# Experts' products from fp16 halves, with the weights split beside the projection

## The chip, the cores and the metric

The kernel runs on one core of one Trainium2 chip. The metric is device time in microseconds, the median of several runs. Engines are named as the profile does: PE is TensorE's matmuls and PEld its weight loads, DVE is VectorE, ACT is ScalarE, POOL is GpSimd, SP is SyncE, which here only issues DMAs. A q behind a name (SPq, ACTq) is that engine's sequencer.

## What is computed

One step of a one-layer encoder on 4096 + 128 tokens of width 1024, everything given in float32:

```python
def block(x, ...):
    mix, states = mixer(rmsnorm(x, ln1_g), ...)      # h @ w_in, causal conv, RG-LRU and gated DeltaNet, @ w_out
    x = x + mix
    x = x + hier_moe(rmsnorm(x, ln2_g), ...)         # top-1 group of 4, top-2 of its 8 experts, softmax weights
    return x, states
# an expert, for every block of 128 token rows that chose it (D_EXPERT = 256):
return (jax.nn.silu(xblk @ w1[e]) * (xblk @ w3[e])) @ w2[e]
```

There are 32 experts. `w1` and `w3` side by side are 1024 x 512, `w2` is 256 x 1024, so an expert has 3 MB in float32. The products must keep float32-like accuracy: a plain fp16 product is not enough, three products of fp16 halves (high x high, low x high, high x low) are what the projection already uses.

## The kernel before

Four phases follow each other, each a block of one program per engine, synchronised by semaphores.

**Projection** (`project_phase`, lines 112 to 574). Tokens are taken in 8 groups of 512 columns and one of 128. For each group PE transposes the normalised rows (T0 to T7, line 287), ACT makes the high half of the transposed rows in fp16 (line 363) and DVE the low half (line 482). Then a written order, `sequence()` (line 100), is walked by PE, ACT and DVE alike: 24 chunks of 128 output columns, kinds Y and X (LRU), Q (12 chunks of q, k, v) and Z. A chunk is 24 fp16 matmuls (line 300): 8 k-steps times three half products, in one of three PSUM banks. For an X or Q chunk ACT copies PSUM to `win` (line 384) and DVE does the causal convolution: a tensor_scalar (line 509) and three scalar_tensor_tensor (line 513). S is ACT's silu of a Q chunk and its store to memory, N the norm of the next group's rows (ACT, then POOL line 260 and 263, then DVE line 468), B the small product for beta and the gate (DVE lines 550 to 556), G and R the recurrence. ACT waits in `S` for DVE's convolution of the chunk before, so ACT is at most one Q chunk ahead of DVE, and PE at most three PSUM banks ahead of ACT. PE starts a group's chunks only when DVE has made all 8 low halves of the rows. In group 0 the weights `w_in` are loaded by SP (line 229) and split into halves as well; from group 1 on SP loads only the next group's rows (line 210). POOL has two tiny instructions per group.

**Mix** (`mix_phase`, from line 603): 33 tiles of 128 tokens through the DeltaNet, the output projection, the router and the expert lists. The change touches only its start.

**Experts** (`experts_phase`, lines 1657 to 1868). 98 blocks of 128 rows. The written order `EXPERTS` (line 1641) is software-pipelined over three stages: T (gather the rows, 8 transposes, copies to SBUF), M (up: 8 float32 matmuls of 512 columns, line 1778; silu; multiply), O (2 transposes; down: 4 float32 matmuls of 512 columns, line 1796; copies; store). Each float32 matmul of 512 columns stands in the trace as two records. In one turn PE does up of block b+1, the transposes of b and b+2, and down of b. Expert weights are double-buffered: SP waits for the last down product of expert e (`following`, line 1725), loads expert e+2 into its place with two DMAs (line 1654), adds one load of 512 KB for the last phase (line 1733), and tells PE when they have landed (line 1719). Since up of the next block is issued before down of this one, the buffer is free only after the next expert's first up product.

**Combine** (`combine_phase`, line 1872): gathers, weighted sum, final norm, store.

Of the kernel before, what the change touches and what calls it, by code (L numbers as in the profile page):

```python
# [21 lines left out]
P = 128  # L22
# [4 lines left out]
GT = 4  # L27
# [25 lines left out]
W13, W2 = KD * 2 * FE, (FE // P) * D  # L53

# [45 lines left out]
def sequence():  # L100

    out = [("Y", 0), ("X", 0), ("Y", 1), ("X", 1), ("G", 0), ("Y", 2), ("X", 2), ("R", 0), ("G", 1), ("Y", 3), ("X", 3),
           ("O", 0), ("R", 1), ("G", 2), ("Q", 0), ("O", 1), ("R", 2), ("G", 3), ("Q", 1), ("S", 0), ("O", 2), ("R", 3),
           ("Q", 2), ("S", 1), ("O", 3)]
    for m in range(3, QC):
        out += [("Q", m), ("S", m - 1)] + [("N", 0)] * (m == 6) + [("B", 0)] * (m == 9)
    return out + [("Z", 0), ("S", QC - 1), ("Z", 1), ("Z", 2), ("Z", 3)]


def project_phase(nc, T, gb, const, cols):
# [6 lines left out]
    with ExitStack() as ctx:  # L119
# [8 lines left out]
        stage = sb("stage", [P, 2, KD, P])  # L128
# [38 lines left out]
        ident = const[:, MATS.index("ident"), :]  # L167
# [32 lines left out]
        carries_ready = sem("carries_ready")  # L200
        table_out = sem("table_out")
# [4 lines left out]
        def _(sp):  # L206
# [6 lines left out]
            sp.dma_start(const[:, :, :], T["mats"]).then_inc(setup_in, 16)  # L213
# [3 lines left out]
            for n, (c, w) in enumerate(wblocks):  # L217
# [11 lines left out]
                sp.dma_start(stage[:, n % 2, :, 0:w], T["w_in"][:, :, c:c + w]).then_inc(weights_in[n % 2], 16)  # L229
            with sp.Fori(2, groups) as g:  # L230
                load(g, GT)
            load(groups, 1)

# [17 lines left out]
        def _(pool):  # L251
# [13 lines left out]
            with pool.Fori(0, groups) as g:  # L265
                group(g, GT)
            group(groups, 1)
# [71 lines left out]
        def _(act):  # L339
# [12 lines left out]
            def split(n):  # L352
# [3 lines left out]
                nc.scalar.activation(w_hi[:, :, c:c + w], stage[:, n % 2, :, 0:w], ACT.Copy, scale=W_SCALE  # L356
# [103 lines left out]
        def _(dve):  # L460
# [10 lines left out]
            def split(n):  # L471
# [3 lines left out]
                nc.vector.scalar_tensor_tensor(w_lo[:, :, c:c + w], stage[:, n % 2, :, 0:w], W_SCALE,  # L475
                                               w_hi[:, :, c:c + w], ALU.mult, ALU.subtract).then_inc(w_split, 1)

            def group(g, nt, stream, following, first=False):
# [6 lines left out]
                for kind, m in seq:  # L485
                    if first and block_of.get((kind, m), len(wblocks)) + 2 < len(wblocks):
                        split(block_of[kind, m] + 2)
                    if kind == "N" and following:
                        norm(g + 1, following)
                    elif kind in "XQ":  # L490
# [76 lines left out]
            with dve.Fori(1, groups - 1) as g:  # L567
                group(g, GT, False, GT)
            group(groups - 1, GT, False, 1)
# [33 lines left out]
def mix_phase(nc, T, gb, const, cols, eid, rank, wts, base, start, tabs):  # L603
    NT, NB = tiles(), blocks()
    H = HEADS
    with ExitStack() as ctx:
# [119 lines left out]
        weights_in = sem("mix_weights_in")  # L726
        w_out_in = [sem(f"w_out_in{n}") for n in range(4)]
# [105 lines left out]
        def _(sp):  # L833
# [82 lines left out]
            for f in range(len(pre)):  # L916
# [32 lines left out]
        def _(pe):  # L949
# [202 lines left out]

            program("pe", pe, {"E": f_step, "F": f_step, "H": f_step, "X": x_step, "Y": y_step, "R": y_step})
# [108 lines left out]
        def _(pool):  # L1262
# [70 lines left out]
            pool.sem_inc(h2_out, 16)  # L1333
            program("pool", pool, {"E": f_step, "F": f_step, "H": f_step, "X": x_step, "Y": y_step, "R": y_step, "Q": y_step})
# [4 lines left out]
        def _(dve):  # L1339
# [291 lines left out]

            program("dve", dve, {"E": f_step, "F": f_step, "H": f_step, "X": x_step, "Y": y_step, "R": y_step}, inversion, split_out)
# [8 lines left out]
EXPERTS = """  # L1641
M.up.pe M.silu.act M.mul.dve
O.gT.pe O.gTc.act
T.T0.pe T.T1.pe T.T0c.act T.T1c.dve
# [5 lines left out]
def load_expert(engine, T, weights, e, p):  # L1650

    w13, w2, loaded = weights
    for dst, src in ((w13, "w13"), (w2, "w2")):
        engine.dma_start(dst[:, p, :], T[src][bass.ds(e, 1)].rearrange("a p n -> p (a n)")).then_inc(loaded[p], 16)


def experts_phase(nc, T, const, cols, eid, rank, start, dest, tabs, weights, kept):
    NT, NB = tiles(), blocks()
    with ExitStack() as ctx:
# [6 lines left out]
        w13, w2, loaded = weights  # L1666
        idx = [sb(f"idx{p}", [P, 1], I32) for p in range(2)]
        xb = [sb(f"rows{p}", [P, D]) for p in range(2)]
        xT = [sb(f"rowsT{p}", [P, KD, P]) for p in range(2)]
        sil = [sb(f"sil{p}", [P, FE]) for p in range(2)]  # L1670
        gu = [sb(f"gu{p}", [P, FE]) for p in range(2)]
        guT = [sb(f"guT{p}", [P, FE // P, P]) for p in range(2)]
# [84 lines left out]
        def _(pe):  # L1757
            ident = const[:, MATS.index("ident"), :]

            def step(n, b, p, did):  # L1760
                if n in ("T0", "T1"):
                    h = int(n[1])
                    bank = (TA, TB)[h]
                    pe.wait_ge(*at("T0c" if h == 0 else "T1c", b, 1))
# [5 lines left out]
                elif n == "up":  # L1770
# [4 lines left out]
                    pe.wait_ge(*at("T0c", b))  # L1775
                    pe.wait_ge(*at("T1c", b))
# [347 lines left out]
```

## Time and profile before

| what | us |
|---|---|
| median of 3 runs | 3889.58 (3886.83 to 3892.31) |
| span of the profiled execution | 3880.7 |
| projection, 0 to 1245.7 | 1245.7 |
| mix, 1245.7 to 2520.8 | 1275.1 |
| experts, 2520.8 to 3718.0 | 1197.2 |
| combine, 3718.0 to 3880.7 | 162.7 |

Busy over the span: PE 3414.8 (88%), PEld 2028.4, DVE 1815.5 (47%), ACT 1315.1, POOL 822.7 (21%). The profiled execution's span lies 8.9 us under the median; a run's time holds the span and what lies around it. PE's busy time counts a matmul from its start to its modelled end, and matmuls overlap, so the pace is read from start to start.

### The profile page before, as it was taken

Reading aid. Unit: us, or ns where it says so; the run is one execution under the profiler, and the core shown is the slowest. Engines: PE = TensorE matmul, PEld = TensorE weight load, DVE = VectorE, ACT = ScalarE, POOL = GpSimd, SP = SyncE. Lnnn points to the kernel's source line nnn. Section 1 sums busy time; section 2 is a strip of 40 time slices with the busy share of each in tenths; the row PEclk is TensorE's granted clock in tenths of the full one; section 3 lists DMA queues with packets and bytes.
Section 4 is the critical chain, followed back from the end, with each engine's and each line's share of the span. In section 5 each row is a group of like instructions: output and inputs, shape, how many; then the busy total and the mean of one; then the engine's idle time right before and its main releaser. Section 6 shows DMA issues by size and latency. Waiting matters only on the chain. (4 is left out here: it accounts for less than half of the span.)

```text
span 3880.7 us, 57463 instructions
## 1 busy us (share of the span) xinstructions
PE 3414.8 (88%) x17482; PEld 2028.4 (52%) x17483; DVE 1815.5 (47%) x4755; ACT 1315.1 (34%) x2585; POOL 822.7 (21%) x1002
## 2 busy tenths in 40 slices
PE   7999999999996789999999999679999999999920
PEld 3444444444445677777777766434444444444410
DVE  6564464465364547777677767411111111111148
ACT  7465365355355233333333343111111111111122
POOL 0000000000000235555444554111111111111145
PEclk9999999999997589999999999889999999999965
DMA  4311111111112254455554443145555456553268
GB/s 144 120 38 49 65 41 51 59 46 51 38 49 74 92 147 137 141 146 140 144 145 138 131 125 115 55 176 200 205 205 200 176 224 233 194 198 126 87 256 334
DMA packets 335720, 513.88 MB, mean 132 GB/s; under 512 B 79968, under 2 KB 228928, under 8 KB 327104
## 3 DMA queue, kind: packets, MB, share of 16 engines
q1 hardware_dynamic: 252400, 279.19, 23.0%
q10 hardware_dynamic: 54288, 146.56, 9.6%
q0 software_dynamic: 28864, 86.09, 6.4%
q8 instruction: 81, 1.33, 0.1%
q14 instruction: 87, 0.71, 0.1%
HBM read 341.49 MB, written 170.26 MB: 132 GB/s over the span
## 5 line engine op out<-in xcount | busy, mean ns | idle before, releaser
L1778 PE MATMUL ebank<-w,rowsT 128*128 x1568 | 705.0, 603 | 34.0 <-SPq L1719 30.7
L300 PE MATMUL pP<-h_hi,w_hi 128*128 128x512 f16 (+1 forms) x1728 | 625.4, 365 | 31.2 <-DVE h_lo L482 16.9
L300 PE MATMUL pP<-h_lo,w_hi 128*128 128x512 f16 (+1 forms) x1728 | 625.2, 365 | 0.0
L300 PE MATMUL pP<-h_hi,w_lo 128*128 128x512 f16 (+1 forms) x1728 | 624.9, 365 | 0.0
L1778 PEld LDWEIGHTS ebank<-w,rowsT 128*128 128x128 f32 x1568 | 301.8, 193 | 423.0 <-issue 423.0
L1845 DVE TENSOR_TENSOR gu<-ebank,sil 128x256 f32<-128x256 f32 x98 | 41.6, 425 | 698.9 <-ACT sil L1813 698.9
L1796 PE MATMUL ebank<-w,guT 128*128 x784 | 353.4, 594 | 2.6 <-ACT guT L1817 2.6
L513 DVE SCALAR_TENSOR_TENSOR cv<-win,cols_sb,cv 128x512 f32<-128x512 f32 (+1 forms) x432 | 305.4, 707 | 35.1 <-issue 3.6
L1813 ACT ACTIVATE sil<-ebank 128x256 f32<-128x256 f32 x98 | 37.6, 383 | 821.3 <-PE ebank L1778 821.3
L300 PEld LDWEIGHTS pP<-h_hi,w_hi 128*128 128x128 f16 x1728 | 172.4, 100 | 219.3 <-issue 28.9
L300 PEld LDWEIGHTS pP<-h_lo,w_hi 128*128 128x128 f16 x1728 | 172.6, 100 | 186.2 <-issue 11.2
L300 PEld LDWEIGHTS pP<-h_hi,w_lo 128*128 128x128 f16 x1728 | 172.6, 100 | 181.7 <-issue 0.8
L260 POOL TENSOR_TENSOR ss<-ss,eps 128x4 f32<-128x4 f32 (+1 forms) x9 | 1.8, 198 | 1110.0 <-ACT junk L348 1110.0
L1796 PEld LDWEIGHTS ebank<-w,guT 128*128 128x128 f32 x784 | 141.0, 190 | 143.7 <-issue 143.7
L1850 DVE COPY yb<-ebank 128x512 f32<-128x512 f32 x98 | 67.8, 692 | 272.8 <-PE ebank L1796 272.8
L1746 POOL DMA_DIRECT2D idx<-table x98 | 55.0, 562 | 658.7 <-PE ebank L1768 654.3
L1749 POOL DMA_INDIRECT rows<-h,idx x98 | 95.5, 974 | 348.0 <-DMA idx<-table 342.8
L384 ACT ACTIVATE win<-pP 128x512 f32<-128x512 f32 (+1 forms) x144 | 80.0, 556 | 233.1 <-PE pP L300 229.3
L1326 POOL DMA_INDIRECT table<-tid,offs x66 | 69.7, 1056 | 336.5 <-DVE offs L1575 300.1
L1768 PE MATMUL ebank<-const,rows 128*128 128x128 f32 x784 | 102.5, 274 | 26.9 <-DMA rows<-h,idx 26.9
L1293 POOL TENSOR_TENSOR B<-Gin,const 128x512 f32<-128x512 f32 x99 | 123.8, 1264 | 0.1
L504 DVE COPY win<-carry 128x3 f32<-128x3 f32 x128 | 21.3, 166 | 217.3 <-ACT win L384 216.6
(336 smaller groups left out, 6149.0 us busy)
## 6 DMA issues: line engine op xcount, KB each, us to landing
w<-in_w SPq DMA_DIRECT2D x32, 2048.0 KB, 9.0
y<-yb ACTq DMA_DIRECT2D x98, 512.0 KB, 4.9
ft<-mixin SPq DMA_DIRECT2D x33, 1280.0 KB, 8.2
mixin<-qo ACTq DMA_DIRECT2D x128, 256.0 KB, 2.0
w<-in_w SPq DMA_DIRECT2D x32, 1024.0 KB, 12.2
xt<-in_x SPq DMA_DIRECT2D x33, 512.0 KB, 5.3
xr<-in_x SPq DMA_DIRECT2D x33, 512.0 KB, 5.3
x<-x2b ACTq DMA_DIRECT2D x33, 512.0 KB, 5.7
```

The source lines that it names most:

```text
L300: ins = nc.tensor.matmul(pP[n % NPB][:, 0:N], w[:, k, c0:c0 + P], h[:, k, 0:N], start=(k + i == 0), stop=(k == KD - 1 and i == 2))
L384: nc.scalar.activation(window(c, 3, stream), shaped(pP[number[kind, m] % NPB][:, 0:N], stream), ACT.Copy, scale=PROJ).then_inc(*act_did.di ...
L513: ins = nc.vector.scalar_tensor_tensor(dst, window(c, j, stream), cw(j), dst, ALU.mult, ALU.add)
L1293: nc.gpsimd.tensor_tensor(Bs[s][:, :, :], Gin[:, :, :], heads(mat(f"level{s}")), ALU.mult).then_inc(*did(n))
L1326: pool.indirect_dma_start(T["table"], bass.IndirectOffsetOnAxis(ap=offs[k][:, 0:1], axis=0), tid[:, 0:1], None).then_inc(ids_out, 16)
L1746: pool.dma_start(idx[p][:, :], T["table"][bass.ds(where, P), :]).then_inc(idx_in[p], 16)
L1749: pool.indirect_dma_start(xb[p][:, :], None, T["h2"], bass.IndirectOffsetOnAxis(ap=idx[p][:, 0:1], axis=0)).then_inc(rows_in[p], 16)
L1768: ins = nc.tensor.transpose(bank[:, k * P:(k + 1) * P], xb[p][:, c * P:(c + 1) * P], ident)
L1778: ins = nc.tensor.matmul((M0, M1)[p][:, :], xT[p][:, k, :], w13[:, bass.ds(s, 1), k * 512:(k + 1) * 512].rearrange("p a n -> p (a n)"), st ...
L1796: ins = nc.tensor.matmul((OA, OB)[h][:, :], guT[p][:, k, :], w.rearrange("p a n -> p (a n)"), start=(k == 0), stop=(k == FE // P - 1))
L1845: nc.vector.tensor_tensor(gu[p][:, :], (M0, M1)[p][:, FE:2 * FE], sil[p][:, :], ALU.mult).then_inc(*did(n))
L1850: nc.vector.tensor_copy(yb[p][:, 512:], OB[:, :]).then_inc(*did(n))
```

## The change

The experts' weights come as 384 pieces of 128 x 512 float32 (32 experts times 12). During the projection's groups 1 to 7 each piece is loaded by SP into one of four staging slots (`stage`, also used for `w_in` in group 0), GpSimd writes its high half in fp16 (times 512), VectorE its low half, and SP stores both halves to a memory buffer `split`. There are two buffers `halves` for the output. The order gets 14 places with four pieces (kind P) in a group: after O3, after each of Q3 to Q11, and after each of Z0 to Z3. Groups 1 to 6 do 56 pieces each, group 7 does 48.

In the experts phase the loads take the halves instead of float32 weights (the same bytes, in 2 KB rows), ACT and DVE make the halves of the transposed rows and of the gated product, and each float32 matmul becomes three fp16 ones. The table of constant matrices is no longer loaded at the start but in the mix phase; the projection keeps a small identity of its own.

```diff
-    out = [... ("Q", 2), ("S", 1), ("O", 3)]
+    out = [... ("Q", 2), ("S", 1), ("O", 3)] + four()
     for m in range(3, QC):
-        out += [("Q", m), ("S", m - 1)] + [("N", 0)] * (m == 6) + [("B", 0)] * (m == 9)
-    return out + [("Z", 0), ("S", QC - 1), ("Z", 1), ("Z", 2), ("Z", 3)]
+        out += [("Q", m), ("S", m - 1)] + [("N", 0)] * (m == 6) + [("B", 0)] * (m == 9) + four()
+    return (out + [("Z", 0), ("S", QC - 1)] + four() + [("Z", 1)] + four() + [("Z", 2)] + four() + [("Z", 3)] + four())
...
+        stage = sb("stage", [P, NRAW, PW])                                        # NRAW, NHALF = 4, 2; PW = 512
+        halves = [sb(f"halves{n}", [P, 2, PW], FP16) for n in range(NHALF)]
...                                                                               (SP)
+            def raw(n, i):
+                sp.dma_start(stage[:, i % NRAW, :], T["raw"][bass.ds(n, 1)].rearrange("a p n -> p (a n)")
+                             ).then_inc(raw_in[i % NRAW], 16)
+            def pieces(base, count, following):
+                for i in range(count):
+                    sp.wait_ge(lo_done, base + i + 1)
+                    sp.dma_start(T["split"][bass.ds(base + i, 1)].rearrange("a p b n -> p (a b) n"), halves[i % NHALF][:, :, :]
+                                 ).then_inc(halves_out[i % NHALF], 16)
+                    if i < following:
+                        raw(base + i + NRAW, i)
...
             with sp.Fori(2, groups) as g:
                 load(g, GT)
+                pieces((g - 2) * PER_GROUP, PER_GROUP, PER_GROUP)
...                                                                               (GpSimd)
+            def piece_hi(g, i):
+                pool.wait_ge(raw_in[i % NRAW], (g - 2) * (PER_GROUP // NRAW * 16) + (i // NRAW + 1) * 16)
+                pool.wait_ge(halves_out[i % NHALF], (g - 2) * (PER_GROUP // NHALF * 16) + (i // NHALF + 1) * 16)
+                pool.sem_inc(piece_begun, 1)
+                nc.gpsimd.tensor_scalar(halves[i % NHALF][:, 0, :], stage[:, i % NRAW, :], W_SCALE, None, ALU.mult
+                                        ).then_inc(hi_done, 1)
+            with pool.Fori(2, groups) as g:
+                for i in range(16):
+                    piece_hi(g, i)
                 group(g, GT)
+                for i in range(16, PER_GROUP):
+                    piece_hi(g, i)
...                                                                               (VectorE)
+            def piece_lo(g, i):
+                dve.wait_ge(hi_done, (g - 1) * PER_GROUP + i + 1)
+                nc.vector.scalar_tensor_tensor(halves[i % NHALF][:, 1, :], stage[:, i % NRAW, :], W_SCALE,
+                                               halves[i % NHALF][:, 0, :], ALU.mult, ALU.subtract).then_inc(lo_done, 1)
...                                                                               (mix phase)
-            for f in range(len(pre)):
+            early_load(0)
+            sp.dma_start(const[:, :, :], T["mats"]).then_inc(const_in, 16)
+            for f in range(1, len(pre)):
                 early_load(f)
...                                                                               (experts)
+O.gT.pe O.gh.act O.gl.dve
+T.T0.pe T.T1.pe T.T0h.act T.T0l.dve T.T1h.act T.T1l.dve
 M.up.pe M.silu.act M.mul.dve
-O.gT.pe O.gTc.act
-T.T0.pe T.T1.pe T.T0c.act T.T1c.dve
 O.d0.pe O.d1.pe O.d0c.act O.d1c.dve O.st.act
...
+    for half in range(2):
+        c = half * (PIECES // 2)
+        src = T["split"][bass.ds(e * PIECES + c, PIECES // 2)].rearrange("a p b n -> p a b n")
+        engine.dma_start(w[:, p, c:c + PIECES // 2, :, :], src).then_inc(loaded[p], 16)
...
                     for k in range(KD):
-                        ins = nc.tensor.matmul((M0, M1)[p][:, :], xT[p][:, k, :], ...)
+                        for i, (x, half) in enumerate(((xh, 0), (xl, 0), (xh, 1))):
+                            ins = nc.tensor.matmul((M0, M1)[p][:, :], x[p][:, k, :],
+                                                   w[:, bass.ds(s, 1), k, half, :].rearrange("p a n -> p (a n)"),
+                                                   start=(k + i == 0), stop=(k == KD - 1 and i == 2))
...
+                elif n == "gl":
+                    dve.wait_ge(*at("gh", b))
+                    nc.vector.scalar_tensor_tensor(whole(gl), GB[:, 0:FE], M_SCALE, whole(gh), ALU.mult, ALU.subtract
+                                                   ).then_inc(*did(n))
```

## Rows read from the trace of the kernel before

**Rows 1.** Windows by phase: us, busy (instructions) per engine, PEclk, DMA share, GB/s.
```profile
742.40:885.70 143.30, 138.41 (x720) 65.11 (x720) 74.75 (x139) 71.12 (x99) 1.21 (x2) 1.00 0.14 51
1170.50:1245.70 75.20, 48.43 (x620) 45.96 (x620) 39.74 (x165) 45.96 (x89) 0.00 (x0) 0.77 0.11 33
2520.80:3718.00 1197.20, 1137.60 (x3332) 554.61 (x3332) 185.40 (x304) 182.51 (x393) 150.53 (x196) 0.98 0.48 182
```

**Rows 2.** Timeline of PE, first and last matmul of a run: start, us, engine, line, form.
```profile
699.80 0.38 PE L300 MATMUL pP<-h_hi,w_lo 128*128 128x512 f16 x1
...
706.28 0.38 PE L300 MATMUL pP<-h_hi,w_lo 128*128 128x512 f16 x1
```

**Rows 3.** Timeline of PE in the experts, two blocks.
```profile
2899.43 3.60 PE L1796 MATMUL ebank<-w,guT 128*128 x8
...
2902.87 7.03 PE L1778 MATMUL ebank<-w,rowsT 128*128 x16
...
2910.83 3.61 PE L1796 MATMUL ebank<-w,guT 128*128 x8
```

**Rows 4.** Waits in the experts, then SP's issues of two loads.
```profile
PE ebank L1778 <- SPq L1719: 30.7, 15, 2.5
...
2625.20 0.86 SPq L1654 DMA_DIRECT2D w<-in_w  x2
...
2650.20 0.89 SPq L1654 DMA_DIRECT2D w<-in_w  x2
```

**Rows 5.** Timeline of DVE in group 4, from its low halves to the next group's.
```profile
742.49 1.41 DVE L482 SCALAR_TENSOR_TENSOR h_lo<-pT,ln,h_hi 128x512 f16<-128x512 f32 x2 [18.60 <-ACT h_hi L363]
...
821.25 0.16 DVE L504 COPY win<-carry 128x3 f32<-128x3 f32 x1
821.49 0.49 DVE L509 TENSOR_SCALAR cv<-win,cols_sb 128x512 f32<-128x512 f32 x1
821.89 0.16 DVE L510 COPY carry<-win 128x3 f32<-128x3 f32 x1
822.24 2.40 DVE L513 SCALAR_TENSOR_TENSOR cv<-win,cols_sb,cv 128x512 f32<-128x512 f32 x3 [0.19 <-issue]
...
842.73 2.74 DVE L468 TENSOR_SCALAR xt<-xt,rs 128x1024 f32<-128x1024 f32 x4 [4.34 <-POOL rs L263]
...
860.01 0.17 DVE L554 SCALAR_TENSOR_TENSOR amax<-asum,alog 128x16 f32<-128x16 f32 x1 [4.86 <-ACT alog L428]
...
885.72 1.41 DVE L482 SCALAR_TENSOR_TENSOR h_lo<-pT,ln,h_hi 128x512 f16<-128x512 f32 x2 [18.60 <-ACT h_hi L363]
```

**Rows 6.** DMA issues: KB each, median us from issue to landing; then one issue row.
```profile
table<-junk SPq DMA_DIRECT2D x2, 256.0 KB, 2.3
mixin<-qo ACTq DMA_DIRECT2D x41, 256.0 KB, 2.0
xt<-in_x SPq DMA_DIRECT2D x4, 512.0 KB, 5.1
w<-in_w SPq DMA_DIRECT2D x26, 1024.0 KB, 12.2
746.11 1.94 SPq L210 DMA_DIRECT2D xt<-in_x  x4
```

**Rows 7.** Timeline of DVE and POOL together at 1285 us.
```profile
1285.74 1.22 DVE L1593 SCALAR_TENSOR_TENSOR w_out_lo<-S_s,w_out_hi 128x1024 f16<-128x1024 f32 x1
1286.87 1.23 DVE L1343 COPY gt<-gb 128x8 f32<-128x8 f32 x1
...
1285.90 2.17 POOL L1274 TENSOR_TENSOR ATf<-ATf,const 128x512 f32<-128x512 f32 x1 [5.67 <-DVE ATf L1395]
```

**Rows 8.** Durations by line: ns min/median/max; and the one large POOL memset.
```profile
L1274 POOL TENSOR_TENSOR ATf<-ATf,const x33: 1262/1272/2175, 1285.9 to 2249.0; 128x512 f32<-128x512 f32 x33
L1425 DVE SCALAR_TENSOR_TENSOR f_lo<-ft,f_hi x33: 682/685/694, 1385.5 to 2438.5; 128x512 f16<-128x512 f32 x33
L253 POOL MEMSET gates<- 128x1024 f32 x1 | 1.0, 952 | 0.4 <-POOLq L2096 0.4
```

More of the change, by code:

```diff
@@ L53 @@
 W13, W2 = KD * 2 * FE, (FE // P) * D
+PW = 512
+PIECES = (W13 + W2) // PW
+PER_GROUP = 56
+NRAW, NHALF = 4, 2
 COLS = {}
@@ L200, in project_phase @@
         carries_ready = sem("carries_ready")
+        raw_in = [sem(f"raw_in{n}") for n in range(NRAW)]
+        piece_begun = sem("piece_begun")
+        hi_done = sem("piece_hi")
+        lo_done = sem("piece_lo")
+        halves_out = [sem(f"halves_out{n}") for n in range(NHALF)]
         table_out = sem("table_out")
@@ L228, in _ @@
                     sp.wait_ge(w_split, n - 1)
-                sp.dma_start(stage[:, n % 2, :, 0:w], T["w_in"][:, :, c:c + w]).then_inc(weights_in[n % 2], 16)
+                sp.dma_start(w_stage[n % 2][:, :, 0:w], T["w_in"][:, :, c:c + w]).then_inc(weights_in[n % 2], 16)
+            def raw(n, i):
[8 more added lines that the diff above has]
+                        raw(base + i + NRAW, i)
+            sp.wait_ge(w_split, len(wblocks))
+            for i in range(NRAW):
+                raw(i, i)
             with sp.Fori(2, groups) as g:
                 load(g, GT)
+                pieces((g - 2) * PER_GROUP, PER_GROUP, PER_GROUP)
             load(groups, 1)
+            rest = NE * PIECES - (groups - 2) * PER_GROUP
+            pieces((groups - 2) * PER_GROUP, rest, rest - NRAW)
+            for n in range(NHALF):
+                sp.wait_ge(halves_out[n], 16 * len(range(n, NE * PIECES, NHALF)) + 16)
             sp.wait_ge(zeroed, 1)
@@ L263, in group @@
                 nc.gpsimd.tensor_tensor(rs[:, 0:n], ss[:, 0:n], neghalf[:, 0:n], ALU.pow).then_inc(*rs_did.did("rs"))
-            with pool.Fori(0, groups) as g:
-                group(g, GT)
-            group(groups, 1)
+            def piece_hi(g, i):
[4 more added lines that the diff above has]
+                                        ).then_inc(hi_done, 1)
+            for s in halves_out:
+                pool.sem_inc(s, 16)
+            group(0, GT)
+            group(1, GT)
+            with pool.Fori(2, groups) as g:
+                for i in range(16):
+                    piece_hi(g, i)
+                group(g, GT)
+                for i in range(16, PER_GROUP):
+                    piece_hi(g, i)
+            for i in range(NE * PIECES - (groups - 2) * PER_GROUP):
+                piece_hi(groups, i)
+                if i == 15:
+                    group(groups, 1)
         @block.tensor
@@ L489, in group @@
                         norm(g + 1, following)
+                    elif kind == "P" and m < pieces:
+                        piece_lo(g, m)
                     elif kind in "XQ":
@@ L567, in _ @@
             with dve.Fori(1, groups - 1) as g:
-                group(g, GT, False, GT)
-            group(groups - 1, GT, False, 1)
+                group(g, GT, False, GT, pieces=PER_GROUP)
+            group(groups - 1, GT, False, 1, pieces=NE * PIECES - (groups - 2) * PER_GROUP)
             group(groups, 1, True, 0)
```

105 lines of the change are left out of this document (60 added, 45 removed).

## The prediction

> **What bounds the kernel now.** I read the windows by phase first. In the projection one full group (the stretch from one group's low halves to the next) takes 143.3 us, PE is busy 138.4 of it at full clock, and DVE 74.75 [rows 1]: PE bounds it, and DVE seems to have 68 us free, POOL nearly all. In the experts PE is busy 1137.6 of 1197.2 us, at a DMA share of 0.48 [rows 1]: PE again. The timeline then gives PE's pace. Thirty-one fp16 matmuls of 512 columns start between 699.80 and 706.28, so one takes 6.48 / 30 = 0.216 us [rows 2]. In the experts one turn takes 2910.83 - 2899.43 = 11.40 us. Its 24 float32 records (16 up, 8 down) start 0.43 us apart: the 8 of line 1796 fill 2902.87 - 2899.43 = 3.44 us [rows 3]. That is 10.3 us, and 1.1 us are left for the ten transposes.
>
> **Experts, removed and added.** 24 records of 0.43 us (10.3) go; 36 fp16 matmuls of 0.216 us (7.8) come. A turn is 7.8 + 1.1 = 8.9 us, so a block saves 2.5 us, and 98 blocks save 245. The other engines follow: ACT has about 2.6 us of work in a turn, DVE about 3.0 (its new low halves at 0.69 us each [rows 8]), both far under 8.9, and the written order gives each copy a product of PE to hide behind. The cost is nothing while a turn is above some 4 us.
>
> What grows is the wait for weights. Before, PE waits 15 times for a load, 30.7 us in all [rows 4]. These are the experts with two blocks: load issues are then 25.0 us apart instead of 2 x 11.4 = 22.8 [rows 4]. The buffer is free only after the next expert's first up, so such an expert covers one turn, 11.4 us, and a load needs 12.2 [rows 6]. With turns of 8.9 us the same bytes take the same time, and each of the 15 waits grows by 2.5: 37 us are given back. Experts with three blocks cover 17.8 us and wait for nothing. If the 2 KB rows make a load slower, up to 20 us, the others wait some 2 us each too: about 15 x 7 + 14 x 2 = 135 us. The rows of 4 KB of xt land 2 MB in about 5 us [rows 6], so I keep 12.2. Experts: -245 + 37 = **-208 us**; bounds -245 and -110.
>
> **Projection, added.** 384 pieces: a load of 256 KB, one POOL instruction, one DVE instruction, a store of 256 KB. By busy time it fits: 56 x 0.69 = 38.6 us on DVE [rows 8] against 68 free. But the pieces stand in DVE's order, and there are only two buffers `halves`. POOL may write piece i+2 only when the store of piece i has landed, and DVE waits for POOL with the next convolution queued behind it. So DVE's time is a chain, and I work it out.
>
> Its terms: low half 0.69 us [rows 8]. An SP issue 1.94 / 4 = 0.48 [rows 6], with a raw load issued between two stores. A store of 256 KB lands 2.0 us after its issue alone, 2.3 beside another [rows 6]; I take 2.3, since raw loads run beside. 0.1 us for a semaphore. POOL's instruction, H, is in no row: one input, one output, fp16. Bounds: the memset of 1024 columns took 0.952 [rows 8], the half with its start is 0.53, with no input; the 512-column product with two inputs took 1.27 [rows 8]. I take 0.9, the middle.
>
> Then the port. A DVE instruction with two SBUF inputs (w_out_lo, the same operation as the new low half) runs from 1285.74 to 1286.96; the POOL product that starts in it takes 2.17 instead of 1.27, and DVE's next small copy, 0.18 us otherwise, takes 1.23 and ends with POOL [rows 7]. They exclude each other here. The convolution's instructions of line 513 have two SBUF inputs too, its tensor_scalar is of a kind with the copy.
>
> One step of a Q chunk, from the moment the convolution is done and two high halves are ready: low halves until 1.3. Store 0 is issued at 0.8 and lands at 3.1, store 1 at 1.8 and lands at 4.1. POOL 3.2 to 4.1; low half 4.2 to 4.9; POOL's next excluded until then, 4.9 to 5.8; low half 5.9 to 6.6. Four pieces: 6.6 us. Then the convolution, from 821.25 to 822.24 + 2.40, less its wait of 0.19: 3.2 us [rows 5], in which POOL makes two more high halves: 0 to 1.8 us longer. Step 9.1 (no exclusion at all) to 11.6; I take **10.8**, near the upper, as rows 7 show exclusion. PE needs 24 x 0.216 = 5.2 us for the chunk, so it waits: DVE is the bound there.
>
> In the Z chunks four sets stand back to back. A round of two pieces is 0.1 + 2.3 + 0.1 + 0.9 + 0.1 + 0.69 = 4.2, with some exclusion 4.35, so 8.7 us for four.
>
> The tail of a group, from DVE's convolution of Q3 (821.25) to the next group's low halves (885.72), takes 64.5 us now [rows 5]. After: set 6.6, nine steps 97.2, norm 2.7 (its wait of 4.3 hides, ACT and POOL are ahead then), B 5.4 with its wait on ACT [rows 5], four sets 34.8: 146.7 us, **+82** for a group. PE can't use the time: it may run four or five chunks ahead and then needs the next group's low halves, which stand behind DVE's last piece. The head of a group (742.49 to 821.25) is unchanged; after idle time PE's granted clock may need some us to come back (its mean is 0.77, between the levels of 1.2 and 2.4 GHz, in the last small group, with PE busy 48 of 75 us [rows 1]), for which I take 0 and up to 4 a group. Six groups with 56 pieces: 492; group 7 with 48 lacks two sets, 82 - 17 = 65. Sum **+557 us**.
>
> Bounds of it: H 0.53, store 2.0, no exclusion: set 5.2, step 8.45, Z set 7.0, and B's wait hidden: tail 5.2 + 76 + 2.7 + 0.5 + 28 = 112.5, +48 a group, 7 x 48 - 14 = 322 in all. H 1.27 with exclusion: set 7.3, step 13, Z set 9.6: tail 171, +106, 7 x 106 - 19 = 723.
>
> Raw loads are hidden: four slots, a landing within 5.1 us [rows 6], two rounds (8.4) to come in. SP issues two DMAs a piece, about 1 us, under the 1.95 us a piece.
>
> **Rules of the skill.** By the row, POOL and DVE excluded each other once, and a partial overlap in the convolution is possible, hence 10.8 between 9.1 and 11.6. The Trainium skill's page "SBUF — State Buffer", section "SBUF: two separate sides", has the shared pair as an exclusive lock held for the whole instruction, by a DVE instruction with two SBUF inputs too. By that rule the step is 11.6, the projection +557 + 7 x 9 x 0.8 = 607. The Trainium skill's page "GPSIMD Engine Reference", section "Performance versus the Vector engine", gives 1.8 cycles an element for a tight loop, 0.77 us for 512; by it, an estimate, every step is 0.3 to 0.5 shorter, some 30 us in all. No row here has that instruction.
>
> **Edits at nothing.** The smaller constant load at the start lands before PE's first operand either way; in the mix phase 704 KB come before the other early loads: 0 to +2 us. ACT's and DVE's added scales ride on instructions that are there. Copy against scaled form: none.
>
> **Sum.** 3880.7 - 208 + 557 = 4230 for the span, and 8.9 us around it as now (median 3889.6): 4239. Between this and the smaller H of a single-input instruction I put the forecast at **4220 us**.
>
> **The rivals.**
> - A, the small price: H near 0.5, stores at 2.0, little exclusion. 3890 - 208 + 322 = 4004. For it: POOL's memset rate. Against: rows 7.
> - B, faster: the round trip is covered, DVE pays only its own 0.69 us. Tail: nine convolutions 29, norm 2.7, B 5.4, pieces 38.6 = 76, +11 a group, +72 in all: 3890 - 208 + 72 = 3754. Faster begins where 7g - 17 < 208, g = 32, that is a tail of 96.7 us, in which 56 pieces have 59 us: 1.05 us a piece, against 1.95 in my chain. It needs stores that land in some 1.0 us; no 256 KB store here lands under 2.0 [rows 6]. DVE's 68 free us speak for it.
> - C, POOL slow and exclusion full: 3890 - 208 + 723 = 4405. For it: rows 7, and POOL's 1.27 for two inputs.
> - D, the experts don't gain (loads in 2 KB rows become their bound, -110): 98 us above the forecast, 4318.
> - That PE's fp16 pace would not hold in the experts: 0.216 us is measured with the same form; price 0.
>
> **How the numbers follow.** Forecast 0.50 (own range 4110 to 4330), A 0.20, C 0.14, D 0.07, B 0.09. Of A a small part could end near the old time. A change within 0.2% (8 us) can't be told from none. Slower: 0.50 + 0.20 + 0.14 + 0.07 less 0.01 = 0.90; same 0.01; faster 0.09. Range 3980 to 4400: it takes in A and nearly all of C, and leaves out B.
>
> **What would show it.** Right: from group 1 on a group takes about 225 us instead of 143; PE idle in the Q part by 5 us a chunk, waiting for ACT's win, and 25 us at a group's end, waiting for low halves; DVE's low half of the weights waiting on POOL, POOL's high half waiting on the store's DMA; POOL's instruction at 0.9 us, longer beside line 513; the store landing 2.0 to 2.5 after issue. In the experts a turn of 8.9 us, 15 waits of 4.5 us for weights, about 990 us in all. Wrong: groups of 150 us (B), or a store landing near 1 us; a turn above 9.5.

## The result, and the profile after

The changed kernel takes 4372.59 us (median of 4 runs, 4367.50 to 4374.85), the kernel before 3890.94 us (4 runs beside them, 3886.83 to 3895.32): ratio **1.1238**, 95% interval 1.1222 to 1.1254. It is 12% slower. The forecast was 4220 us with a range of 3980 to 4400: the time lies in the range, 27 us under its upper end, but outside the 4110 to 4330 that the forecast kept for itself. The profiled execution has a span of 4365.8 us against 3880.7 before, 485 us more.

First the windows of the kernel after, by phase (columns as in [rows 1]): one full group of the projection, the part of it with pieces, its last 18 us, the small last group, the experts.

```profile
653.70:896.10 242.40, 146.95 (x720) 68.15 (x720) 118.20 (x195) 71.66 (x97) 89.21 (x58) 0.81 0.46 152
732.99:878.00 145.01, 71.51 (x389) 32.51 (x387) 68.04 (x111) 26.11 (x42) 76.38 (x50) 0.76 0.60 199
878.00:896.10 18.10, 0.00 (x0) 0.00 (x0) 4.85 (x7) 0.00 (x0) 11.35 (x8) 0.50 0.74 231
1837.70:1913.30 75.60, 46.60 (x620) 43.96 (x620) 39.71 (x166) 44.92 (x85) 0.00 (x0) 0.79 0.11 33
3193.10:4202.50 1009.40, 901.43 (x4508) 461.41 (x4508) 285.75 (x500) 231.44 (x491) 151.57 (x196) 0.96 0.62 216
```

Against [rows 1] a full group grew from 143.3 to 242.4 us and the experts shrank from 1197.2 to 1009.4 us. The projection ends at 1913.3 instead of 1245.7 (+668), the phase between takes 1279.8 us instead of 1275.1 (+5), the experts give 188 back: +668 + 5 - 188 = +485. In a full group no engine is full: PE is busy 147 of 242 us, DVE 118, POOL 89. That is the mark of a chain.

The page's costliest groups of the kernel after (columns: line, engine, operation, tiles, count | busy, mean ns | idle time just before them and what ended most of it):

```profile
L304 POOL TENSOR_SCALAR halves<-stage 128x512 f16<-128x512 f32 x384 | 597.0, 1556 | 1109.4 <-DMA split<-halves 796.0
L353 PE MATMUL pP<-h_hi,w_hi 128*128 128x512 f16 (+1 forms) x1728 | 644.3, 377 | 304.3 <-ACT win L437 282.1
L533 DVE SCALAR_TENSOR_TENSOR halves<-stage,halves 128x512 f16<-128x512 f32 x384 | 262.1, 696 | 540.6 <-POOL halves L304 540.6
L340 PE MATMUL pT<-ident_sb,xt 128*128 128x128 f32 x132 | 24.9, 346 | 362.1 <-DVE h_lo L540 347.7
```

Read it from PE backwards. PE lost 282 us waiting for ACT's window (line 437), which waits for DVE's convolution, and 348 us at the ends of groups waiting for DVE's `h_lo`. DVE lost 541 us waiting for POOL's high half. POOL lost 796 us waiting for the store of `halves`. Of those 796, 496 are six waits of 81 to 90 us at the heads of groups: POOL has filled both buffers ahead, and DVE's order has no piece there until Q3. They cost nothing. The other 300 us, and 190 more of short waits that the profile puts down to issue (one of them is followed to a store's landing below, in the part on the store), are what DVE's 541 stand on: there the store's round trip is under everything.

PE's waits in the full group above (engine, tile, line, releaser: us, times, longest):

```profile
PE pT L340 <- DVE h_lo L540: 52.7, 1, 52.7
PE pP L353 <- ACT win L437: 39.0, 4, 20.1
```

PE runs ahead through the Q part with four waits, and then stands for 53 us at the end of the group. (Here and below, the head of a group is what stands before Q3, the Q part Q3 to Q11 with their sets of pieces, the Z part the sets after Z0 to Z3.)

DVE's timeline in the Z part of that group (start, us, engine, line, form, idle time and releaser), and POOL's below it:

```profile
872.14 0.69 DVE L533 SCALAR_TENSOR_TENSOR halves<-stage,halves 128x512 f16<-128x512 f32 x1 [1.68 <-POOL halves L304]
874.34 0.69 DVE L533 SCALAR_TENSOR_TENSOR halves<-stage,halves 128x512 f16<-128x512 f32 x1 [1.51 <-POOL halves L304]
876.73 0.69 DVE L533 SCALAR_TENSOR_TENSOR halves<-stage,halves 128x512 f16<-128x512 f32 x1 [1.69 <-POOL halves L304]
...
896.14 1.41 DVE L540 SCALAR_TENSOR_TENSOR h_lo<-pT,ln,h_hi 128x512 f16<-128x512 f32 x2 [2.71 <-issue]
```
```profile
872.82 1.49 POOL L304 TENSOR_SCALAR halves<-stage 128x512 f16<-128x512 f32 x1 [0.71 <-issue]
875.21 1.49 POOL L304 TENSOR_SCALAR halves<-stage 128x512 f16<-128x512 f32 x1 [0.90 <-DMA split<-halves]
```

A buffer's round is 876.73 - 872.14 = 4.59 us: low half until 872.83, then 2.38 us until POOL may write this buffer again at 875.21 (issue, landing, semaphore), then POOL's 1.49. Two buffers: 2.3 us a piece, and 16 pieces in the Z part take 37 us in which PE has nothing left to do.

The DMA issues of the kernel after (KB each, median us to landing), the answer to [rows 6]:

```profile
stage<-in_raw SPq DMA_DIRECT2D x384, 256.0 KB, 2.9
split<-halves SPq DMA_DIRECT2D x384, 256.0 KB, 2.0
w_halves<-split SPq DMA_DIRECT2D x64, 1536.0 KB, 10.6
```

In the experts, two matmuls one block apart, and the wait for weights (engine, line, releaser: us, times, longest), against [rows 3, 4]:

```profile
3305.66 0.38 PE L1869 MATMUL ebank<-w_halves,guT_lo 128*128 x1
...
3314.52 0.38 PE L1869 MATMUL ebank<-w_halves,guT_lo 128*128 x1
```
```profile
PE ebank L1849 <- SPq L1789: 65.9, 15, 7.9
```

A turn is 8.86 us instead of 11.40, and the same 15 waits have grown from 30.7 to 65.9 us.

### The profile page after: what moved, and what is told of

Same layout as the page of the kernel before. It is cut to its first block and busy times, and to the rows that moved or that the text cites. A ratio compares the mean times of both kernels' runs of the same rounds, so it can differ in the third digit from the quotient of the medians.

```text
span 4365.8 us, 65877 instructions
## 1 busy us (share of the span) xinstructions
PE 3239.0 (74%) x18658; PEld 1953.1 (45%) x18659; DVE 2213.6 (51%) x5335; ACT 1368.1 (31%) x2683; POOL 1421.1 (33%) x1386
## 5 line engine op out<-in xcount | busy, mean ns | idle before, releaser
L304 POOL TENSOR_SCALAR halves<-stage 128x512 f16<-128x512 f32 x384 | 597.0, 1556 | 1109.4 <-DMA split<-halves 796.0
L1849 PE MATMUL ebank<-w_halves,rowsT_hi 128*128 x1568 | 500.4, 391 | 78.0 <-SPq L1789 65.9
L533 DVE SCALAR_TENSOR_TENSOR halves<-stage,halves 128x512 f16<-128x512 f32 x384 | 262.1, 696 | 540.6 <-POOL halves L304 540.6
L1849 PE MATMUL ebank<-w_halves,rowsT_lo 128*128 x784 | 306.6, 391 | 0.0
L1849 PEld LDWEIGHTS ebank<-w_halves,rowsT_hi 128*128 128x128 f16 x1568 | 157.2, 100 | 272.1 <-issue 108.4
L1869 PE MATMUL ebank<-w_halves,guT_hi 128*128 x784 | 249.2, 379 | 2.4 <-DVE guT_lo L1924 2.4
L1929 DVE SCALAR_TENSOR_TENSOR gu<-ebank,sil 128x256 f32<-128x256 f32 x98 | 41.6, 425 | 395.3 <-ACT sil L1888 395.3
L461 ACT ACTIVATE qo<-cv 128x512 f32<-128x512 f32 (+1 forms) x108 | 64.1, 594 | 543.4 <-DVE cv L573 543.0
L1934 DVE TENSOR_SCALAR yb<-ebank 128x512 f32<-128x512 f32 x98 | 67.8, 692 | 172.9 <-PE ebank L1869 172.9
L1869 PE MATMUL ebank<-w_halves,guT_lo 128*128 x392 | 148.6, 379 | 0.0
## 6 DMA issues: line engine op xcount, KB each, us to landing
w_halves<-split SPq DMA_DIRECT2D x64, 1536.0 KB, 10.6
```

What stands on the lines that cost most here:

```text
L304: nc.gpsimd.tensor_scalar(halves[i % NHALF][:, 0, :], stage[:, i % NRAW, :], W_SCALE, None, ALU.mult).then_inc(hi_done, 1)
L461: nc.scalar.activation(qo[:, slot, 0:N], cv[:, slot, 0:N], ACT.Silu).then_inc(*act_did.did(f"S{m}"))
L533: nc.vector.scalar_tensor_tensor(halves[i % NHALF][:, 1, :], stage[:, i % NRAW, :], W_SCALE, halves[i % NHALF][:, 0, :], ALU.mult, ALU.sub ...
L1849: ins = nc.tensor.matmul((M0, M1)[p][:, :], x[p][:, k, :], w[:, bass.ds(s, 1), k, half, :].rearrange("p a n -> p (a n)"), start=(k + i == ...
L1869: ins = nc.tensor.matmul((OA, OB)[h][:, :], g[p][:, k, :], down.rearrange("p a n -> p (a n)"), start=(k + i == 0), stop=(k == FE // P - 1 ...
L1929: nc.vector.scalar_tensor_tensor(gu[p][:, :], (M0, M1)[p][:, FE:2 * FE], PROJ, sil[p][:, :], ALU.mult, ALU.mult).then_inc(*did(n))
```

## The experiments

"Before" below is the unchanged kernel, run beside each on the same chip.

**1. One part at a time.** The experts' part alone:

```
 projection: order of the chunks as before, no pieces
+            fill(...)   # 384 plain stores of w_hi into split
 experts:    three fp16 products, as changed
```

> Only the experts' half of the change: the projection is in its old order, without pieces; the memory buffer of halves is filled by plain stores from the projection's own fp16 weights, on which nobody waits (so the experts' weights are not the right ones). If the gain and the loss of the change are separate (my theory), this stands at 3890 - 188 (experts 1009 us instead of 1197) + 5 (mix) = 3707 us. Rival: the experts' phase gains less here, because something of it depends on the projection; then above 3730.

3695.02 us, ratio 0.9495 (0.9479 to 0.9511): -196 us. The fp16 products are worth what the sum said (208), within 12 us.

The projection's part alone:

```
 projection: pieces as changed
-experts:    three fp16 products
+experts:    float32, as before
```

> Only the projection's half: the pieces are made as in the changed kernel, the experts use float32 weights as before. Theory (all of the loss lies in the projection): 3890 + 668 + 5 = 4563 us, a full group 242 us. Rival (part of the loss is in the later phases): below 4540.

4554.56 us, ratio 1.1702 (1.1679 to 1.1726): +664. With -196 that makes +468; both together measured +482. The parts add up within 14 us, so the loss is the split's.

**2. What in the split costs.** The store left out:

```
-                    sp.dma_start(T["split"][...], halves[i % NHALF][:, :, :]).then_inc(halves_out[i % NHALF], 16)
+                    sp.sem_inc(halves_out[i % NHALF], 16)
```

> As e2, with the 384 stores of halves left out; SP frees the buffer at once. Theory A (the landing of the store in a two-buffer round sets the pace): only GpSimd's 1.49 us and small gaps are left, a Q step falls from 11.4 to about 6.8 us, a set in the Z chunks from 9.2 to about 6.6, a full group to about 181 us, the kernel to 3890 + 5 + 7 x 38 - 13 = 4150 us. Theory B (GpSimd's slow instruction and its exclusion with VectorE set it): a group stays above 215 us, the kernel above 4390.

4286.07 us, ratio 1.1013 (1.0990 to 1.1035): 268 us under the run with the stores, 395 still over before. Neither theory's number: the store's landing is worth 268 of the 664 us, not all. A group takes 203.8 us (778.1 to 981.87) and not 181: a Z set of four pieces takes 5.8 us where theory A had 6.6, but a Q step mostly 8.3 to 9.0 where it had 6.8. DVE's timeline in its Z part, and the one row of POOL's for 13 pieces in succession, show what is left:

```profile
971.86 1.09 DVE L532 SCALAR_TENSOR_TENSOR halves<-stage,halves 128x512 f16<-128x512 f32 x1 [0.37 <-POOL halves L303]
973.31 1.09 DVE L532 SCALAR_TENSOR_TENSOR halves<-stage,halves 128x512 f16<-128x512 f32 x1 [0.37 <-POOL halves L303]
974.77 1.09 DVE L532 SCALAR_TENSOR_TENSOR halves<-stage,halves 128x512 f16<-128x512 f32 x1 [0.37 <-POOL halves L303]
```
```profile
956.96 19.23 POOL L303 TENSOR_SCALAR halves<-stage 128x512 f16<-128x512 f32 x13 [0.29 <-DMA stage<-in_raw]
```

In the Z part the high halves go back to back, one each 1.455 us, and DVE follows in step: POOL's own duration is the pace there when the store is gone. DVE's low half is 1.09 us here, not 0.69.

POOL's duration tested the other way, with stores:

```
-                nc.gpsimd.tensor_scalar(halves[i % NHALF][:, 0, :],   stage[:, i % NRAW, :],   W_SCALE, None, ALU.mult)
+                nc.gpsimd.tensor_scalar(halves[i % NHALF][:, 0, 0:P], stage[:, i % NRAW, 0:P], W_SCALE, None, ALU.mult)
```

> The pieces made as in the changed kernel, the experts in float32, and GpSimd makes only the first 128 of the 512 columns of each high half (the rest holds zeros, so the stored halves are not the weights'). Compared with the run that differs in nothing else, 4554.56 us. Theory (GpSimd's 1.49 us stands once in every round of two pieces): a quarter of the columns takes some 0.4 us, 1.1 us less in each of 28 rounds, 31 us a group, 6.9 groups, some 210 us: 4345 us. Rival (only the store's landing counts, GpSimd is beside it): 4555 us, as before.

4408.68 us, ratio 1.1329 (1.1297 to 1.1362): -146 against 4554.56 where the theory said -210 and the rival 0. POOL's instruction fell to 0.58 us; the store's median landing rose from 2.0 to 2.5 us and took part of it back. POOL stands in the round, in series with the store.

**3. Take the round trip away: more buffers, another order.**

```
-NRAW, NHALF = 4, 2
+NRAW, NHALF = 4, 4
```

> The changed kernel with four buffers for the halves in place of two (the order of the sixty products' chunks and pieces is left as it is; a scratch row is made fp16 to pay for the room). Theory (with two buffers the next but one high half waits for the store of this one to land, so that a set of four pieces takes two rounds of low half, issue, landing and high half): the store's landing leaves the round, and the pace is what GpSimd and the raw loads give, 1.84 us a piece in the last stretch of the run with four buffers and the pieces spread. A set of four falls from 11.4 to about 7.4 us beside a Q chunk and from 9.2 to 7.4 beside a Z chunk: 9 x 4.0 + 4 x 1.8 = 43 us a group, 6.9 groups, some 300 us: 4070 us. Rival (GpSimd and VectorE shut each other out of memory, and that sets the pace whatever the buffers): 4300 us or more.

4077.45 us, ratio 1.0478 (1.0456 to 1.0501): 295 us off, 7 us from the forecast. A group takes 204.0 us, as without any store. So two more buffers are worth as much as no store, and the rival falls. As all stores are still made here, this points at the wait for their landing, not at the bytes that they move.

With two buffers and the pieces spread (6, 5, 1, 2, 2, 1 after chunks of the head, 2 beside each of Q3 to Q11, 2 before the norm, 19 in the Z sets):

> The changed kernel with its two buffers, and the pieces spread as in the run with four (17 before Q3, 2 beside each of Q3 to Q11 and 2 more before the norm, 19 in the Z sets). Theory (two buffers give a piece every 2.3 us, 4.59 us for a round of two; a convolution of 3.5 us and two low halves cover it beside Q chunks, nothing covers it in the Z sets): Q steps stay near 5.7 us, the Z part is 19 x 2.3 = 44 us against 35 with four buffers: 9 us x 6.9 groups over the 3918 us of the run with four, 3980 us. Rival (the two buffers hold the pace everywhere): 4200 us or more, since 56 rounds of one piece with everything in the chain would take some 4 us each.

4038.60 us, ratio 1.0381 (1.0362 to 1.0400). That is 59 over the theory's 3980. The Z part of a group took 44.8 us, as reckoned (44), but the head, which I had at nothing, came 5 us later than with four buffers, and the Q part took another 5 more. Spreading alone is worth 334 us, four buffers alone 295.

Both:

> The whole change with four buffers of halves instead of two and the 56 pieces of a group spread over all its chunks (6 and 5 in the first two places, then 1 or 2, two after each Q chunk, 5 after each Z chunk). Theory A: the store's landing is covered, GpSimd needs 56 x 1.49 = 83 us of a group's 143, VectorE 75 + 39 = 114: a group takes 145 to 155 us and the kernel 3890 - 188 + 5 + 7 x 7 = 3756 us, faster than both. Theory B (exclusion: VectorE and GpSimd share 114 + 83 = 197 us): a group takes at least 190 us, the kernel 4030 or more.

3918.07 us, ratio 1.0067 (1.0050 to 1.0083), still 0.7% over before: between the theories, 162 above mine. A group takes 177.3 us. One round trip was gone and the next one was there. The waits of POOL in that group:

```profile
POOL halves L309 <- DMA stage<-in_raw: 81.9, 29, 26.4
```
```profile
723.06 5.85 POOL L309 TENSOR_SCALAR halves<-stage 128x512 f16<-128x512 f32 x4 [12.25 <-DMA stage<-in_raw]
```

The longest, 26.4 us, falls where the order has no piece due. The timeline row shows one that counts: SP had issued the four x loads ahead of the raw loads, and POOL stood for 12.25 us at the head of the group; then 19 pieces stood in the Z sets.

**4. An even pace.** Pieces 20 / 20 / 16 (head / beside Q / Z sets), and each x load among the pieces:

```
+                    if i % 3 == 0 and 6 <= i < 6 + 3 * n:
+                        sp.dma_start(xt[:, i // 3 - 2, :], ...)
```

> The whole change with four buffers and the pieces at a more even pace: 20 before Q3 (8, 5, 1, 2, 2, 2), 20 beside Q3 to Q11, 16 in the four sets of the Z chunks, and the four loads of x issued one by one among the pieces in place of all four ahead of them. Compared with the four-buffer run with the pieces spread, 3918.07 us. Theory (there GpSimd stands idle for 12.25 us at the start of a group for its raw loads, behind the x loads, and 19 pieces then take 35 us at the end, where TensorE waits): the end falls to 16 x 1.6 = 26 us and a group from 177 to about 166 us, 6.9 groups: 3840 us. Rival (VectorE's own work, full from the G chunks on, takes back at Q3 what is put there): 3918 us or more.

3884.12 us, ratio 0.9988 (0.9973 to 1.0002): no difference from before; a group takes 174.4 us, between the 166 of the theory and the 177 of the rival, so what was put ahead of Q3 was hidden only in part. The theory's 3840 us was 44 too low.

The 16 high halves of the Z sets on ACT:

```
+                    elif kind == "P" and ON_POOL <= m < pieces:   # ACT, activation Copy
+                        piece_hi(g, m)
```

> As the kernel with the even pace, but ScalarE makes the high halves of the 16 pieces of the Z sets (it is busy for 4 of the last 38 us of a group), GpSimd the other 40. Theory (in the Z sets GpSimd's 1.49 to 1.65 us a piece is the pace): a piece takes 1.3 us there, the raw loads' pace (2.9 us of landing, the two halves and the issue over four slots), 16 x 0.3 = 5 us a group, 6.9 groups, 35 us below the kernel with the even pace: 3805 us. Rival (the raw loads or the stores set the pace, not GpSimd): the same as the kernel with the even pace, or above it where ScalarE's evictions wait behind the high halves.

3862.76 us, ratio 0.9933 (0.9911 to 0.9954): 21 us under the even pace, where the theory had 35. A group takes 169.6 us. Here is its Z part:

```profile
990.00:1021.40 31.40, 7.20 (x42) 4.06 (x39) 11.96 (x19) 12.56 (x22) 3.22 (x3) 0.70 0.95 341
```

DMA share 0.95 at 341 GB/s: of the 10.7 MB moved there, 16 pieces are 8 MB in and out. In so dense a stretch the transfers themselves are the bound, whoever makes the halves. The pieces must stand where DMA is idle.

Only 10 pieces in the Z sets, 24 in the head, 4 in DVE's wait for ACT:

```
-        out += ... [("B", 0)] * (m == 9) + take(2)
+        out += [("B", 0)] + take(4) + [("C", 0)] if m == 9 else take(2)   # C: the rest of B
```

> As the kernel with the even pace and ScalarE's high halves in the Z sets, but only 10 pieces stand in the Z sets in place of 16: 24 stand before Q3, and 22 beside Q3 to Q11, 4 of them in the wait of VectorE's dt work for ScalarE (4.87 us idle there). Theory (in the Z sets of the run before, 16 pieces took 31.4 us with the DMA engines 0.95 busy at 341 GB/s, 1.6 us a piece, while TensorE was busy for 7 us of it): 6 x 1.6 = 10 us a group come off the end and are hidden where the DMA share was 0.40 to 0.64: a group falls from 169.8 to about 160 us, 6.9 groups, 65 us: 3798 us. Rival (VectorE is full before Q3, 20.8 of 24 us, and what is put there comes back as a wait of TensorE's for ScalarE's window): 3862 us, as before it.

3816.78 us, ratio **0.9821** (0.9804 to 0.9838), 1.8% under before, where I expected 3798. A group takes 163.8 us where I expected 160.

**5. Why the high half took 1.49 us.** Five forms on POOL beside the first group:

> The changed kernel; beside the first group, where GpSimd had nothing to do, it runs five forms of its high half on a tile of its own, 12 times each and one after the other: float32 to fp16 of 512 columns (the form of the change), float32 to float32, fp16 to fp16, a plain copy float32 to fp16, and 128 columns of the first. What made the high half 1.49 us where my estimate was 0.9? Theory (the scalar form costs GpSimd a fixed rate per column, whatever the types): 512 columns take 1.4 to 1.5 us in every type, the plain copy too, and 128 columns 0.5 to 0.6 us, as in the run with a quarter of the columns (0.58). Rival (the turning of float32 into fp16 is what costs): float32 to float32 falls to 0.9 us, and the turning forms stay at 1.49. The kernel's time is the changed kernel's, 4373 us, since GpSimd's extra work ends beside the first group.

```profile
L314 POOL TENSOR_SCALAR halves<-trial x12: 1489/1521/2111, 12.7 to 93.9; 128x512 f16<-128x512 f32 x12
L316 POOL TENSOR_SCALAR trial<-trial x12: 1489/1660/2151, 14.7 to 95.6; 128x512 f32<-128x512 f32 x12
L318 POOL TENSOR_SCALAR halves<-halves x12: 1489/1491/2105, 16.7 to 97.8; 128x512 f16<-128x512 f16 x12
L320 POOL CAST halves<-trial x12: 611/778/1673, 19.0 to 99.4; 128x512 f16<-128x512 f32 x12
L322 POOL TENSOR_SCALAR halves<-trial x12: 529/777/1312, 19.7 to 100.2; 128x128 f16<-128x128 f32 x12
```

(ns, min/median/max.) I go by the shortest of twelve; some of the others are longer, and what lengthened them was not separated. The types don't matter, and the rival falls. But the theory is wrong for the copy: without a scalar POOL needs 0.61 us at best for the same 512 columns (median 0.78). The scalar form costs (1489 - 529) / 384 = 2.5 ns a column. The kernel took 4373.51 us in its one run, as the changed one.

So the weights were split unscaled:

```
-                nc.gpsimd.tensor_scalar(halves[...][:, 0, :], stage[...], W_SCALE, None, ALU.mult)
+                nc.gpsimd.tensor_copy(halves[...][:, 0, :], stage[...])
```

> As the fastest kernel so far (10 pieces in the Z sets, 3816.78 us), but the experts' weights are split without the factor of 512, so that GpSimd's high half is a plain copy from float32 to fp16 (0.61 us alone in the run of the forms, against 1.49 for the form with a scalar); ScalarE and VectorE use 1.0 in place of 512, and the outputs are scaled back by 16 and 4 alone. Theory (GpSimd is no longer the pace anywhere, but most of its 1.67 us a piece was already beside other work; what is left is that VectorE's low halves and convolutions meet it less often: 0.80 us a low half against 0.69, 56 of them, and 12 us a group in which VectorE waits for GpSimd): 6 to 10 us a group, 6.9 groups, 55 us: 3760 us. Rival (the raw loads and VectorE's own work set the pace, and a shorter high half gives nothing): 3817 us.

3793.28 us (3780.92 to 3795.57), ratio **0.9741** (0.9723 to 0.9758): the fastest, 2.6% under before and 13% under the changed kernel. Between theory and rival: POOL's busy time fell from 534 to 247 us, a group from 163.8 to 159.3 us. The rows of that run:

```profile
645.25:804.59 159.34, 141.22 (x720) 66.98 (x720) 121.20 (x195) 77.31 (x107) 37.03 (x48) 0.95 0.67 231
```
```profile
L315 POOL CAST halves<-stage 128x512 f16<-128x512 f32 x322 | 246.6, 767 | 842.9 <-DMA stage<-in_raw 841.8
```

POOL is still kept waiting by the raw loads; what that idle time costs was not tested alone. PE is busy 141 of 159 us. Most of the other 18 is one wait at the group's end (PE's row, then the window of that wait):

```profile
805.40 1.97 PE L351 MATMUL pT<-ident_sb,xt 128*128 128x128 f32 x8 [12.59 <-DVE h_lo L562]
792.81:805.40 12.59, 0.00 (x2) 0.01 (x1) 4.36 (x8) 6.43 (x11) 1.81 (x3) 0.71 1.00 378
```

The DMA engines are busy all through it (share 1.00, 378 GB/s): here too the transfers hold the last pieces. The last 3.8 of the 12.6 us lie between DVE's last low half and its next `h_lo`, in no wait that the profile names.

## Why the prediction came out as it did

**The bound of the projection: right.** The store's round trip with two buffers, DVE in step with it, PE waiting for ACT's window in the Q part and for `h_lo` at the end: each wait is in the rows above, and the runs without the store (268 us) and with four buffers (295 us) show that the round trip causes the largest part of the loss. PE's idle time is cut up otherwise than I wrote: not 5 us a chunk and 25 us at the group's end, but 39 us in four waits and 53 us at the end. The sum doesn't change by it, since it was made along DVE. The head of a group, 79.2 us against 78.8, shows that the clock's return cost at most 0.5 us there, as taken. Rival B, the covered round trip, had 1.05 us a piece as its break-even; the changed kernel has 2.3 in the Z part. The two fastest runs get under the old time by other means: in the last a group takes 159.3 us, 16 over before, times 6.9 groups 110 us, less than the 196 of the experts.

**The term mis-sized: H.** "I take 0.9, the middle" was too low, and the upper bound of 1.27 too: POOL's instruction takes 1.49 us.

```profile
L304 POOL TENSOR_SCALAR halves<-stage x384: 1477/1488/2124, 157.2 to 1835.5; 128x512 f16<-128x512 f32 x192
```

I had reasoned from the product of two inputs (1.27) that one input could not take longer. The runs of forms show that POOL's time goes by the kind of operation: with a scalar 1.49, a copy 0.61, the two-input product 1.27 [rows 8]. (On DVE and ACT I had taken copy and scaled form as equal, and they are: 0.692 and 0.597 us for 128 x 512 read from `ebank` in the experts, before and after.) Put through the prediction's own walk, H = 1.49 makes the set 6.6 + 2 x 0.59 = 7.8 us, the step 12.0, the Z set 9.9 at the most: tail 7.8 + 108 + 2.7 + 5.4 + 39.6 = 163.5, +99 a group, +79 for the last, 673 in all. Measured: set 7.8 (732.95 to 740.72), steps 11.7 on average, the four Z sets 38.5 together, norm 3.4, B 5.5, tail 163.2, +668 in all. So the nine steps are 2.6 us shorter together and the Z sets 1.1, the norm is 0.7 longer, and 2.7 us of DVE before its next `h_lo`, which the profile puts down to issue, were not in the sum: before, such time could lie under DVE's wait of 18.6 us [rows 5].

**The store: right in the Z part, too short by 1.2 us once in every Q set.** 2.0 us median, and 2.38 from low half to POOL against the 2.5 taken. SP's issue is mostly 0.33 to 0.36 us by the trace, less than 0.48. But the second store of each set beside a Q chunk lands 3.0 to 4.3 us after its issue (70 of them, median 3.5), where the walk had 2.3:

```profile
734.97 0.58 SPq L252 DMA_DIRECT2D split<-halves  x1
738.59 1.49 POOL L304 TENSOR_SCALAR halves<-stage 128x512 f16<-128x512 f32 x1 [0.81 <-issue]
```

This store landed 3.5 us after its issue, at 738.5, and POOL went on at 738.59. The walk had POOL wait at this place too, but for DVE's low half, by exclusion. The time came out right (0.8 us a set with H at 1.49) and the cause was another: that is luck. A raw load and a store of ACT's are issued within the 1.2 us before it; that they delay it is likely and was not tested.

**Exclusion of DVE and POOL: the size right, the picture too strong.** The step's upper end counted a full POOL instruction for each meeting. In the changed kernel the three instructions of line 573 take 2.60 to 2.72 us instead of 2.40 when POOL meets them, and small copies 0.57 instead of 0.16:

```profile
801.55 0.57 DVE L564 COPY win<-carry 128x3 f32<-128x3 f32 x1
802.21 0.49 DVE L569 TENSOR_SCALAR cv<-win,cols_sb 128x512 f32<-128x512 f32 x1
802.61 0.57 DVE L570 COPY carry<-win 128x3 f32<-128x3 f32 x1
803.26 2.72 DVE L573 SCALAR_TENSOR_TENSOR cv<-win,cols_sb,cv 128x512 f32<-128x512 f32 x3
```

The convolution of a step takes 3.4 to 4.35 us instead of 3.2: 0.2 to 1.2 us longer, 0.7 on average, where I took 1.0. The Trainium skill's page "SBUF — State Buffer", section "SBUF: two separate sides", calls the shared pair an exclusive lock for the whole instruction. By that, a low half of two SBUF inputs and a high half would follow each other, 0.69 + 1.49 = 2.18 us a piece; the run without stores has 1.455, with the low half at 1.09. For this pair of instructions the trace does not bear it out; for POOL's two-input product [rows 7] does.

**Rule on POOL's rate.** The page "GPSIMD Engine Reference" of the Trainium skill, section "Performance versus the Vector engine", has 0.77 us for 512 elements in a tight loop. The scalar form takes twice that here. The plain copy comes near it: 0.61 us at best, medians of 0.78 among the forms and 0.67 in the fastest run.

**Experts: right within 20 us.** Turn 8.86 (8.9 foreseen), 15 waits of 4.4 us on average (4.5 foreseen). The 10.6 us of a load's DMA can't be set beside the 12.2 of [rows 6], since it is a median over the first and the second DMA of each load. The second ones, which PE waits for, land 12.4 us after their issue (median of the 15 that the trace tells), 12.2 before. So the 2 KB rows cost nearly nothing and rival D falls. (The 2 MB of xt, from which I argued this, land in 7.8 us before and not in about 5.) 188 or 196 us came instead of 208. The clock took part of what is missing. PE behind one wait, in the kernel after and then in the one before (a timeline each):

```profile
3297.57 0.60 PE L1849 MATMUL ebank<-w_halves,rowsT_hi 128*128 x1 [3.87 <-SPq L1789]
3297.97 0.63 PE L1849 MATMUL ebank<-w_halves,rowsT_lo 128*128 x1
3298.40 1.06 PE L1849 MATMUL ebank<-w_halves,rowsT_hi 128*128 x2
...
3303.07 0.38 PE L1849 MATMUL ebank<-w_halves,rowsT_lo 128*128 x1
```
```profile
3137.93 8.82 PE L1778 MATMUL ebank<-w,rowsT 128*128 x16 [1.99 <-SPq L1719]
```

After: 13 matmuls take 5.50 us instead of 13 x 0.216 = 2.81, at the lower of the two levels (1.2 GHz; the granted clock of 3297.50 to 3303.07 is 0.50, after 3.87 us in which PE stood). Behind 12 of the 15 waits, 107 matmuls start so far apart, some 0.42 us instead of 0.216: 22 us. Before, 7 of the 15 waits were followed by 16 records in 8.82 us instead of 7.03 [rows 3], 13 us. The difference is 9 us. Another 10.1 us stand in 13 short waits before line 1849 that the profile puts down to issue. 98 x 2.54 - 35 - 9 - 10 = 195; the 7 us between that and 188 stay open.

**Edits at nothing: nearly.** The phase between grew by 5 us, of which I had 0 to 2.

**The sum.** 557 became 668, -208 became -188, 0 became 5: 4220 became 4373. The first is H: with it the walk gives 673. I had also put the forecast 19 us below the sum of 4239, for a smaller H, which was the wrong way. The time ended next to rival C (4405), which had a slow POOL and full exclusion: the first was true, even slower than C's 1.27, and the second wasn't. So the range held by its width, and by the bounds of C, more than by the forecast.

## What to carry to other kernels

Free time on an engine is no room for work that comes through a round trip: count how long each buffer is away (produce, store, landing, refill), divide by the number of buffers, and compare that with the cadence that the surrounding order leaves. Where it is longer, more buffers and an even spread come before a faster instruction; here they were worth 455 us together. A shorter instruction counts as well while it stands in the round: a high half of 0.58 us gave 146 us with two buffers, the plain copy 24 us once the pace was even. And a duration for a form that the trace lacks needs a bound from the same kind of operation: fewer inputs did not mean a shorter instruction.

## What the runs showed of the hardware that I had not expected

- POOL, 128 x 512: with one scalar 1.49 us in float32 or fp16 alike, plain copy float32 to fp16 0.61 us at best (median 0.67 in the fastest run). 128 columns with the scalar 0.53 us.
- DVE's low half beside POOL's high half: 1.09 us instead of 0.69, while POOL kept its 1.45 to 1.49.
- Loads and stores of 256 KB, issued as fast as slots came free, kept the DMA engines at a share of 0.95 and 341 GB/s; raw loads and stores then landed in 4.2 us (medians of that stretch) instead of 2.9 and 2.0.
- With a raw load and a store of ACT's just issued, the second of two stores of 256 KB landed after 3.5 us (median of 70) instead of 2.0.
